# Attention with stationary values and streaming probabilities, and RWKV's operands turned in whole 128x128 transposes

## The edit

The product of attention is swapped: the values (64 columns of one key head) are stationary and the turned numerators stream, so that the result comes out channel-major. Two heads share the array, one in columns 0 to 63 and one in 64 to 127. `turn_out` and its eviction are gone. As the row sums now lie along the free axis, the reciprocals are spread over the partitions by four matmuls against the identity (a new bank group, "rb"), copied out by ScalarE, and VectorE multiplies by them. The reciprocals are made earlier on VectorE, ahead of its evictions.

In `flips`, the 24 quarter matmuls against 64x64 identities that turn three operands are replaced by six transposes of 128x128. The minus sign that one of them carried moves into a mask and into the scale of the copy of "y2".

```diff
@@ list_groups
-            if j > 0:
-                order.add(("ot", l, j - 1), "A")
...
             for h in range(NQ):
                 order.add(("pt", l, j, h), "AV"[h % 2])
+            order.add(("rb", l, j), "A")
             order.add(("pv", l, j), "V")
-        order.add(("ot", l, NT - 1), "A")
@@ TensorE, attention
-                def turn_out(j):
-
-                    order.wait_emptied(pe, ("pv", l, j))
-                    b = psum[order.open(pe, ("ot", l, j))]
-                    for t in range(2):
-                        ins = tr(b[:, P * t:P * t + P], o_tok[:, 2 * t:2 * t + 2, :], ident)
-                    end(ins)
-
...
-                    if j > 0:
-                        turn_out(j - 1)
...
+                    rows = psum[order.open(pe, ("rb", l, j))]
                     b = psum[order.open(pe, ("pv", l, j))]
-                    for h in range(NQ):
-                        order.wait_emptied(pe, ("pt", l, j, h))
-                        kv = h // 2
+                    for t in range(2):
+                        for g in range(2):
+                            order.wait_emptied(pe, ("pt", l, j, 2 * t + g))
                         for i, (pos, kb) in enumerate(blocks):
                             v = cv_tok if kb is None else qkv[:, kb, 384:512]
-                            ins = mm(b[:, HD * h:HD * h + HD], pT[h][:, pos, :], v[:, HD * kv:HD * kv + HD],
-                                     start=(i == 0), stop=(i == len(blocks) - 1))
+                            for g in range(2):
+                                ins = mm(b[HD * g:HD * g + HD, P * t:P * t + P], v[:, HD * t:HD * t + HD], pT[2 * t + g][:, pos, :],
+                                         start=(i == 0), stop=(i == len(blocks) - 1), tile_position=(0, HD * g), skip_group_check=True)
+                        if t == 0:
+                            pe.wait_ge(s_recip, l * NT + j + 1)
+                            for x in range(2):
+                                for g in range(2):
+                                    one = att[:, j % 2, 16 + 2 * x + g:17 + 2 * x + g]
+                                    last = mm(rows[HD * g:HD * g + HD, P * x:P * x + P], one.broadcast_to([P, HD]), ident,
+                                              start=True, stop=True, tile_position=(0, HD * g), skip_group_check=True)
+                            end(last)
                     end(ins)
-                turn_out(NT - 1)
@@ TensorE, flips
-                    b = [psum[order.open(pe, ("tq", l, step, par))] for par in PAR]
-                    for x, (X, eye) in enumerate(((EX[e][:, :, 0], id64), (BT[e], nid64), (KD[e], id64))):
-                        for hp in HP:
-                            for par in PAR:
-                                for c in range(2):
-                                    at_ = 128 * x + CH * hp
-                                    ins = quarter(b[par][:, at_:at_ + CH], chunk(X[:, hp], c), eye, par, c)
-                                if (x, hp) == (2, 1):
-                                    end(ins)
+                    for part, Xs in enumerate(((EX[e][:, :, 0], BT[e]), (KD[e],))):
+                        b = psum[order.open(pe, ("tq", l, step, part))]
+                        to = b[:, 0:256 * len(Xs)].rearrange("p (a x h d) -> p a x h d", a=2, x=len(Xs), h=2)
+                        for x, X in enumerate(Xs):
+                            for hp in HP:
+                                ins = tr(to[:, :, x, hp, :], X[:, hp], ident)
+                        end(ins)
@@ ScalarE
-                def take_out(j):
-
-                    b = take(("ot", l, j))
-                    end(ac(mixT[:, 0:2, P * j:P * j + P], b[:, 0:256].rearrange("p (t n) -> p t n", t=2), ACT.Copy))
+                def take_recip(j):
+
+                    b = take(("rb", l, j))
+                    if j > 0:
+                        order.wait_emptied(act, ("pv", l, j - 1))
+                    end(ac(recip_rows, b[:, 0:256].rearrange("p (t n) -> p t n", t=2), ACT.Copy))
...
-                    if j > 0:
-                        take_out(j - 1)
                     for h in (0, 2):
                         b = take(("pt", l, j, h))
                         end(ac(pT[h].rearrange("p a b -> p (a b)")[:, lo:hi], b[:, lo:hi], ACT.Copy))
+                    take_recip(j)
                     if j + 1 < NT:
                         exps(j + 1)
-                take_out(NT - 1)
...
-                    for par in range(2):
-                        b = take(("tq", l, step, par))
-                        end(ac(S.TQ[:, par, 1:4], b[:, 0:384].rearrange("p (a b c) -> p a b c", a=3, b=2), ACT.Copy))
+                    for part, (lo, n) in enumerate(((1, 2), (3, 1))):
+                        b = take(("tq", l, step, part))
+                        end(ac(S.TQ[:, :, lo:lo + n], b[:, 0:256 * n].rearrange("p (a x h d) -> p a x h d", a=2, x=n, h=2), ACT.Copy))
@@ VectorE, attention
                     if j + 1 < NT:
                         maxima(j + 1)
+                    ve.wait_ge(s_exp, l * NT + j + 1)
+                    chain.did(v.tensor_tensor(A[:, 16:20], A[:, 8:12], A[:, 12:16], ALU.add))
+                    chain.settle()
+                    v.reciprocal(A[:, 16:20], A[:, 16:20]).then_inc(s_recip, 1)
...
                     for h in (1, 3):
                         b = take(("pt", l, j, h))
                         end(v.tensor_copy(pT[h].rearrange("p a b -> p (a b)")[:, lo:hi], b[:, lo:hi]))
-                    ve.wait_ge(s_exp, l * NT + j + 1)
-                    chain.did(v.tensor_tensor(A[:, 16:20], A[:, 8:12], A[:, 12:16], ALU.add))
-                    chain.settle()
-                    chain.did(v.reciprocal(A[:, 16:20], A[:, 16:20]))
-                    chain.settle()
                     b = take(("pv", l, j))
-                    end(v.tensor_tensor(o_tok, b[:, 0:256].rearrange("p (h d) -> p h d", h=NQ),
-                                        A[:, 16:20][:, :, None].broadcast_to([P, NQ, HD]), ALU.mult))
+                    order.wait_emptied(ve, ("rb", l, j))
+                    end(v.tensor_tensor(mixT[:, 0:2, P * j:P * j + P], b[:, 0:256].rearrange("p (t n) -> p t n", t=2),
+                                        recip_rows, ALU.mult))
```

More of the change, by code:

```diff
@@ L64 @@
 CONSTS = [("ident", 128), ("ones", 128), ("fold", 8), ("eps", 2), ("blk", 128), ("band", 512), ("mab", 512), ("m16", 128), ("m16n", 128),
-          ("m32", 128), ("m64", 128), ("id64", CH), ("nid64", CH), ("cos", 128), ("sin", 128), ("dft64", 256), ("dft128", 256),
+          ("m32", 128), ("m64", 128), ("id64", CH), ("cos", 128), ("sin", 128), ("dft64", 256), ("dft128", 256),
           ("scan", 128), ("rank", 8), ("upper", 128), ("slots", SLOTS), ("spare", 2), ("tok", NT)]
@@ L174, in constants @@
         strict, inclusive = before.astype(np.float32), (before | (r == q)).astype(np.float32)
-        put("mab", np.concatenate([-strict, -inclusive, strict, inclusive], 1), 4 * CH * d)
+        put("mab", np.concatenate([-strict, inclusive, strict, inclusive], 1), 4 * CH * d)
         same = lambda n: r // n == q // n
@@ L181, in constants @@
     put("id64", (r == q).astype(np.float32))
-    put("nid64", -(r == q).astype(np.float32))
     inv = 10000.0 ** (-np.arange(16, dtype=np.float32) / 16)
@@ L614, in build @@
         conv_u = view(arena, SPARE, 2, TOK + 4)
-        o_tok = view(arena, T3 + 4352, 4, HD)
+        recip_rows = view(arena, T3 + 4352, 2, P)
         v1 = [view(arena, MIX + 4 * TOK, 2, 256)] + [view(arena, V1 + 512 * j, 2, 256) for j in range(4)]
@@ L715, in build @@
                                              sem("qk_roped"))
-        s_max, s_exp = sem("row_max_ready"), sem("exp_done")
+        s_max, s_exp, s_recip = sem("row_max_ready"), sem("exp_done"), sem("row_reciprocals")
         s_cz, s_conv = sem("conv_zeroed"), sem("conv_done")
@@ L1441, in _ @@
                 HP, PAR = range(2), range(2)
-                id64, nid64 = cst("id64", CH), cst("nid64", CH)
+                id64 = cst("id64", CH)
                 chunk = lambda x, c: x[:, CH * c:CH * c + CH]
@@ L1663, in _ @@
                 for j in range(NT):
-                    order.wait_emptied(pe, ("ot", l, j))
+                    order.wait_emptied(pe, ("pv", l, j))
                 order.wait_emptied(pe, ("f2c", l, 0))
@@ L2117, in _, with copy @@
                         end(ac(pT[h].rearrange("p a b -> p (a b)")[:, lo:hi], b[:, lo:hi], ACT.Copy))
+                    take_recip(j)
                     if j + 1 < NT:
                         exps(j + 1)
-                take_out(NT - 1)
-                def copy(name, step, dst):
+                def copy(name, step, dst, scale=1.0):
                     b = take((name, l, step))
@@ L2126, in copy @@
                            if len(dst.shape) == 3 else b[:, 0:int(np.prod(dst.shape[1:]))].rearrange(
-                               "p (a b c) -> p a b c", b=dst.shape[-2], c=dst.shape[-1]), ACT.Copy))
```

(9 more changed lines are left out.)

## The computation

```python
# latent attention: 4 blocks of 128 queries, window of 3 key blocks, and 128 context keys
lw = jnp.einsum('bnqhgd,bnkhd->bhgnqk', qb, kw) * scale            # 4 query heads, 2 key heads, 64 wide
lc = jnp.einsum('bnqhgd,bchd->bhgnqc', qb, k_ctx) * scale
p = softmax_with_sink(jnp.concatenate([lw, lc], axis=-1), sink)     # one sink logit more per row
out = einsum('bhgnqk,bnkhd->bnqhgd', pw, vw) + einsum('bhgnqc,bchd->bnqhgd', pc, v_ctx)

# RWKV: both directions, 4 heads of 64
def step(S, inp):
    r_t, w_t, k_t, v_t, z_t, b_t = inp
    sz = jnp.einsum('bhvk,bhk->bhv', S, z_t)
    S = S * w_t[:, :, None, :] + sz[..., None] * b_t[:, :, None, :] + v_t[..., None] * k_t[:, :, None, :]
    return S, jnp.einsum('bhvk,bhk->bhv', S, r_t)
```

## Where the time went without the edit

| | |
|---|---|
| time, median of 3 runs (range) | 2141.2 us (2139.48 to 2141.6) |
| profiled execution | 2135.24 us, span 2133.4 us, mean granted clock 0.979 |
| TensorE matmul busy | 1991.2 us, 93% of the span |
| VectorE, ScalarE, GpSimd busy | 1147.7, 759.6, 358.2 us |
| share of the chain that ended last | TensorE 80%, VectorE 9%, issue 3%, DMA 3%, ScalarE 2% |
| of it the RWKV quarters (L1433), probabilities times values (L1422), scores (L1374) | 10%, 1%, 1% |

### Its profile

The page is one execution under the profiler, slowest core; times in us unless marked ns, Lnnn a source line. Parts: engine busy times, 40 slices in busy tenths (PEclk is TensorE's granted clock), DMA queues, the critical chain, the costliest instruction groups (busy, mean ns, idle before and its releaser), DMA issues.

```text
span 2133.4 us, 49854 instructions
## 1 busy us (share of the span) xinstructions
PE 1991.2 (93%) x21362; PEld 1822.0 (85%) x21362; DVE 1147.7 (54%) x2290; ACT 759.6 (36%) x1326; POOL 358.2 (17%) x413
## 2 busy tenths in 40 slices
PE   4999988889999999999899898889889999999995
PEld 2989687876899999999899778876689999999995
DVE  3202754453767666764501665444566666666664
ACT  3421443421521122122532254331344444444442
POOL 2223315500000000000233225430001011010110
PEclk8999989999999999999999999999889999999998
DMA  9343020000244433442122020000266566666675
GB/s 344 120 145 114 6 80 7 4 3 30 90 158 158 158 104 134 158 158 100 46 80 80 5 81 8 4 4 1 99 230 209 204 225 207 209 214 214 213 231 186
DMA packets 180427, 257.17 MB, mean 121 GB/s; under 512 B 9168, under 2 KB 119200, under 8 KB 180032
## 3 DMA queue, kind: packets, MB, share of 16 engines
q1 hardware_dynamic: 175216, 237.84, 32.0%
q0 software_dynamic: 4992, 16.13, 3.0%
HBM read 239.79 MB, written 16.78 MB: 120 GB/s over the span
## 4 chain that ended last, share of the span: by engine, by line
PE 80%; DVE 9%; issue 3%; DMA 3%; ACT 2%; SPq 1%; DVEq 0%; POOL 0%; ACTq 0%; POOLq 0%
PE bank L1105 56%; PE bank L1433 10%; PE bank L1676 6%; DMA ring<-in_moe_w 2%; PE bank L1422 1%; PE bank L1374 1%; PE bank L1010 1%; PE bank L1052 1%; DVE arena L2821 1%; DVE arena L2765 1%; PE bank L1399 1%; DMA ring<-in_w_in 1%; SPq L902 1%; PE bank L1362 1%; DVE arena L2717 1%
## 5 line engine op out<-in xcount | busy, mean ns | idle before, releaser
L1105 PE MATMUL bank<-g_hi,w_hi 128*128 128x224 f32 (+1 forms) x1376 | 393.5, 286 | 3.7 <-issue 3.6
L1105 PE MATMUL bank<-g_lo,w_hi 128*128 128x224 f32 (+1 forms) x1376 | 391.6, 285 | 0.0
L1105 PE MATMUL bank<-g_hi,w_lo 128*128 128x224 f32 (+1 forms) x1376 | 390.8, 284 | 0.0
L2557 DVE TENSOR_TENSOR w_lo<-ring,w_hi 128x1024 fp32r<-128x1024 f32 x192 | 232.3, 1223 | 131.4 <-ACT w_hi L2233 131.2
L1105 PE MATMUL bank<-proj 128*128 128x320 f32 (+1 forms) x1184 | 282.2, 326 | 17.5 <-DVE proj L2294 17.5
L1433 PE MATMUL bank<-arena 64*64 64x64 f32 (+1 forms) x8640 | 262.3, 226 | 35.7 <-issue 21.2
L1433 PEld LDWEIGHTS bank<-arena 64*64 64x64 f32 x8640 | 246.4, 134 | 50.9 <-issue 27.0
L1105 PEld LDWEIGHTS bank<-g_hi,w_hi 128*128 128x128 f32 x1376 | 264.6, 192 | 5.2 <-issue 4.5
L1105 PEld LDWEIGHTS bank<-g_lo,w_hi 128*128 128x128 f32 x1376 | 264.6, 192 | 0.4
L1105 PEld LDWEIGHTS bank<-g_hi,w_lo 128*128 128x128 f32 x1376 | 264.4, 192 | 0.0
L2233 ACT ACTIVATE w_hi<-ring 128x1024 fp32r<-128x1024 f32 x192 | 201.6, 1057 | 130.3 <-PE bank L1105 107.5
(11 more groups left out here) (311 smaller groups left out, 3000.4 us busy)
## 6 DMA issues: line engine op xcount, KB each, us to landing
ring<-in_moe_w SPq DMA_DIRECT2D x100, 1024.0 KB, 6.9
ring<-in_ffn_w SPq DMA_DIRECT2D x30, 1024.0 KB, 9.2
ring<-in_mod_w SPq DMA_DIRECT2D x28, 1024.0 KB, 6.1
arena<-in_mod_w SPq DMA_DIRECT2D x20, 1024.0 KB, 6.7
ring<-in_w_in SPq DMA_DIRECT2D x20, 1024.0 KB, 8.1
ring<-in_w_out SPq DMA_DIRECT2D x8, 1024.0 KB, 8.3
ring<-in_dft SPq DMA_DIRECT2D x4, 1024.0 KB, 6.7
ring<-in_ffn_w SPq DMA_DIRECT2D x4, 768.0 KB, 6.3
```

Of the source, the lines that this page charges most:

```text
L1105: ins = mm(out, lhs[x], rhs[y], start=(first and i == 0), stop=(last and i == 2))
L2557: v.tensor_tensor(dst[1], src, f32(dst[0]), ALU.subtract).then_inc(s_lo2, 1)
```

## Forecast, written ahead of the run

TensorE was taken to bound both stages, though not alone, alternating with VectorE. Gains of 8 us from attention and 4 us from RWKV gave 2129 us, with 2119 to 2139 us as the range.

## Timing with the edit

New time over old: 0.9922, so faster.

The changed kernel takes 2122.21 us, median of 4 runs (2117.82 to 2125.08), against 2140.34 us for the kernel before in the same measurement: ratio 0.9922, 95% interval 0.9903 to 0.9941. That is 17 us less by the ratio; the profiled executions stand 17.4 us apart (spans 2133.4 and 2116.0 us).

What follows compares the result with a forecast made beforehand.

Steps and rivals of the forecast that it cites:

- The mis-sized term of RWKV: RWKV stages: six transposes (0.7 us) replace 48 quarter records (0.9 us at 19 ns each) per step; 4 us gained in all.
- hidden behind VectorE's steps: RWKV stages: of the 5 us saved in 20 steps some hides behind VectorE, leaving 4 us.
- The term of attention: Attention: product and output transposes get cheaper on TensorE, partly off the path; 4 us gained per layer, 8 us in all.
- The pace of the product: Attention's product with the values: new records of 128 columns take 60 to 65 ns, about 15 us for all 240.
- column groups run beside each other: Attention's product: two column groups overlap, as four did at 67 ns for a record of 256 columns.
- halved the 2.89 us: Attention's chain: the product's 2.89 us for a middle tile halves; spreading (0.5 us) and reciprocals (0.4 us) join it.
- the later start of the exponentials: Attention: ScalarE starts the next exponentials up to 2.5 us later, costing about 1 us before the last tile.
- The other side: Both stages: no column overlap, late exponentials, attention 6 us longer, quarters' overlap drained; 2148 us; slower given 0.04.

## Looking back

### Why the prediction was right on the time and wrong on where it comes from

**The outcome.** The forecast was 2129 us, 12 us less: 8 us from attention and 4 us from RWKV's transposes. Measured were 2122.21 us, inside the range of 2119 to 2139 us, with the two parts the other way round: the RWKV stages gained 15.7 us, attention 3.8 us in layer 1 and 0.1 us in layer 2. So the time came out near for a reason that is partly luck: RWKV was priced 12 us too low and attention 4 us too high, and the two errors cancel in part.

**The main cause.** Six transposes in place of 48 quarter records take 840 records out of the RWKV stages, and in the fast stretches there the records run faster than their instructions come in. With the transposes alone the kernel took 2126.09 us against 2138.89 us, and the two stages took 13.2 us less, with TensorE busy as long as before (0.9 us more) and idle 14.1 us less. The time put down to issue fell from 27.1 to 15.3 us. In the changed kernel 127 records start 16 ns apart and then none for 1.9 us; the 16 KB packets of instructions, one for about 128 records, never start less than 3.3 us apart, and where gaps stand at both ends 3.9 us in the mean, some 30 ns for a record. Of the 171 idle times put down to issue in these stages of eight kernels, 170 end 2.1 to 3.0 us after the start of a packet. With the identity's additions left out, 320 records that run at 16 ns, the stages got 8.8 us shorter, 27.5 ns for each (one run, and like stages differ by up to 2.5 us). That TensorE waits for instructions in these gaps is shown by where they end, by the time that the transposes gave back as idle time, and by what a record is worth. What sets the distance of the packets stays open; it was not varied.

**The mis-sized term of RWKV.** The prediction took 19 ns for a quarter record, the pace at which 46 of them ran in a row, and got 0.2 to 0.3 us a step, 4 us in all. The pace inside a row leaves out the gap that comes after it. At 30 ns the 48 records cost 1.44 us; the six transposes took 0.81 us on the chain; the difference is 0.63 us, by this estimate 12.6 us in 20 steps, near the 13.2 us measured for the transposes alone. The rows of before showed the gap already. In its chain of waits, a run of quarters that ends an RWKV stage:

```profile
1427.45 5.74 PE bank L1433 x251
1433.20 1.17 issue
1434.37 0.85 PE bank L1433 x22
```

5.74 us for 251 records is 23 ns each, and with the 1.17 us behind them 28 ns. The prediction also took off some of the gain as hidden behind VectorE's steps; the 13.2 us measured leave no room for that.

**What the time of such stretches isn't.** It isn't arrival alone. With each transpose done twice (0.66 us more a step to run, few records more) the stages took 10.4 us more, of 13.2 us added; some 1.4 us of it is half clock, so about 9 us are the edit's. The whole kernel took only 2.9 us more by the medians, and this difference stays open. With 42 records of one column added to each step the stages took 16.7 us more, mostly as busy time of some 15 ns a record; in layer 2 6.8 us of the stage ran at half clock, which is part of it. That run can't tell arrival from execution, as the six transposes and the added records of a step run 1.46 us, about as long as 48 quarter records need to arrive (1.44 us). The runs fit a stretch that costs the larger of what its records run and what they need to arrive; that rule was not tested by itself.

**The term of attention.** The pace of the product was foreseen well: 60 to 65 ns for a record, and 16 records took 0.87 to 1.10 us, 54 to 69 ns each. The forecast that column groups run beside each other held. What failed is what this was worth on the path. The chain of one middle tile of layer 2 after the change (L2782 VectorE's eviction, L1411 the product, L1418 the spreading, L1371 the next scores, L2743 the masks, L2745 the row maxima):

```profile
1251.50 0.59 DVE arena L2782
...
1252.22 1.10 PE bank L1411 x16
1253.32 0.44 PE bank L1418 x8
1253.75 0.87 PE bank L1411 x16
1254.62 1.54 PE bank L1371 x15
...
1256.19 1.57 DVE arena L2743 x3
...
1257.79 1.76 DVE params L2745
```

Product and spreading take 2.41 us on the chain, against 2.89 us for the product of a middle tile before. The prediction halved the 2.89 us, but that row held 24 records, three heads: the first head's 8 were multiplied while VectorE was still evicting, off the path. Now all 32 wait for the eviction. 0.5 us is saved, and the reciprocals ahead of the eviction take 0.3 us of it back. From one set of scores to the next the middle tile took 10.48 us before and 10.35 us after.

**The last tile.** The prediction priced the later start of the exponentials at 1 us, ahead of the last tile; it cost more than 2 us:

```profile
1262.58 0.38 ACT arena L2102
1262.97 2.39 ACT arena L2092 x8
1265.36 0.02 issue
1265.38 0.21 ACT params L2095
1265.60 0.04 issue
1265.64 1.53 PE bank L1401 x12
```

ScalarE copies the spread reciprocals first (L2102), then makes the last tile's exponentials (L2092), and TensorE stands until they are done. The last stretch went from 14.98 us only to 14.60 us. With the exponentials put ahead of that copy it took 12.31 us in layer 2, so this wait ate 2.3 us there (one run).

**Layer 1's 4 us.** From the second set of scores to the first quarter, attention took 35.14 us before and 34.74 us after where the clock was granted in full, and 38.6 to 40.2 us in the three of four stages of unchanged attention in which 10 to 14 us at half the clock (1.2 GHz) fell into it. In the changed attention of five kernels the half clock lasted 3.4 us or was absent, and the stretch took 34.74 to 36.36 us. Layer 1's gain is thus largely a shorter time at half clock. In a sixth kernel with the new attention, the one with the exponentials ahead, a half clock of 13.7 us did fall into layer 2, so the shorter time isn't assured by the change, and what decides it stays open. With attention alone changed the kernel took 2134.41 us against 2138.89 us, a ratio of 0.9978 whose interval reaches just past 1.

**The other side.** The strongest way to a slower kernel was priced at 2148 us: column halves that don't overlap, exponentials that stop TensorE at every tile, and transposes that break the quarters' overlap. The halves overlap (54 to 69 ns for a record), the exponentials stop TensorE at the last tile only, and the RWKV stages got shorter.

### What to carry to other kernels

Price short matmuls by the distance over several hundred of them, idle time put down to issue included, and not by the pace inside a row: here 16 to 20 ns in a row were about 30 ns with the gaps, and fewer, larger instructions won although TensorE was busy as long as before. Where a product waits for an eviction, ask which part of it ran before the wait; halving the whole gains only on what was behind it. And when a copy is put ahead of work that another engine waits for, look at the last tile, where nothing covers it.

### What the runs showed of the hardware

A float32 record that loads one column of weights and streams one column took some 15 ns, hardly less than a quarter record of 64 columns at its fastest (16 ns), so shrinking such matmuls gained next to nothing. TensorE's idle time put down to issue ended 2.1 to 3.0 us after the start of a 16 KB packet of instructions, 170 times of 171. Two column groups of 64 beside each other took 54 to 69 ns for a record of 128 columns, against 108 ns for the scores' records (3.44 us for 32) that fill all columns.
